# Expert blocks of 32 slots on four column groups, combining sums kept in PSUM for a layer, and a ring of 18 weight units

### Which function is being tuned?

```python
def grouped_moe(h, w_router, b_router, w_gate, w_up, w_down):
    ...
    wts, local = lax.top_k(cand, TOP_K)          # TOP_K = 2
    wts = wts / jnp.sum(wts, axis=-1, keepdims=True)
    e_idx = g_sel[:, None] * EXPERTS_PER_GROUP + local
    ...
    def block_ffn(args):
        xb, e = args
        return (jax.nn.silu(xb @ w_gate[e]) * (xb @ w_up[e])) @ w_down[e]

    ys = lax.map(block_ffn, (xs, block_e)).reshape(cap, D)
    ys = (ys * slot_w[:, None]).astype(h.dtype)
    return jnp.zeros((N + 1, D), h.dtype).at[slot_tok].add(ys)[:N]
```

### What was edited?

Blocks have 32 slots, and a product runs on four column groups of 32 stationary columns, each over 256 outputs. The combining products of all blocks of a layer add up in PSUM banks 0 to 4, which VectorE clears before the first block and reads once after the last. The matrix of the combining product is built by comparison from rows kept for the layer, not by transposes. Six more weight units lie in memory that the mixer uses (`hT`, `big` and the arena); from the second expert on, loads wait for the mixer's end and take 18 units in turn, so that three experts go round the ring twice. The core of the diff:

```diff
-BLK = 64
+BLK = 32
...
-NSLOT = 12
+NBASE, NEXTRA = 12, 6
+NSLOT = NBASE + NEXTRA
 UK = 2
 UQ = KC // UK
+NG = P // BLK
+GW = D // NG
...
+        extra = [hT[:, :, :].rearrange("p a b -> p (a b)")[:, 0:UK * D], big[:, :, :].rearrange("p a b -> p (a b)")[:, 0:UK * D]]
+        extra += [cut("moe", UK * D) for _ in range(NEXTRA - 2)]
...
+        def expert_slot(b, u):
+            return (12 * b + u) % NSLOT
...
+                def expert_load(e, b):
+                    if b == 1:
+                        sp.wait_ge(mix_open, l + 2)
+                    seen = [sp.snap(blk[k]) for k in range(3)]
+                    for u in range(3 * UQ):
+                        s = expert_slot(b, u)
+                        sp.wait_ge(freed[s], unit_uses(s, l, PRE[s], seen[third(s)]))
+                        sp.sem_inc(tick, 1)
+                        sp.dma_start(slot(s), exp_v[u // UQ][bass.ds(l * E + e, 1), u % UQ]
+                                     .rearrange("a p k c -> (a p) k c")).then_inc(loaded[s], 16)
...
-                def half_products(bank, src, s, k):
-                    for nh in range(2):
-                        last = mm(ps[nh * 64:nh * 64 + 64, bank, :], chunk(src, k), ring[:, s, k % UK, nh * 512:nh * 512 + 512],
+                def quarter_products(bank, src, s, k):
+                    for g in range(NG):
+                        last = mm(ps[g * BLK:(g + 1) * BLK, bank, 0:GW], chunk(src, k), slot(s)[:, k % UK, g * GW:(g + 1) * GW],
                                   k == 0, k == KC - 1)
                     return last
 
-                def combine(j):
-                    for hf in range(2):
-                        last = mm(ps[:, PAIR_BANKS[j][hf], 0:T], ysb[hf * 64:hf * 64 + 64, j * P:(j + 1) * P],
-                                  selT[hf * 64:hf * 64 + 64, :], True, True)
+                def combine_prompt():
+                    for j in range(2):
+                        for g in range(NG):
+                            last = mm(acc(2 * g + j), ysb[g * BLK:(g + 1) * BLK, j * P:(j + 1) * P],
+                                      selT[g * BLK:(g + 1) * BLK, 0:SEQ], False, True)
                     return last
 
+                def combine_samples():
+                    for j in range(2):
+                        last = mm(ps[:, SMP_BANK, j * P:(j + 1) * P], ysb[:, j * P:(j + 1) * P], selT_smp, False, True)
+                    return last
...
+                        product(BANK_A, xg, 0).then_inc(V.gate_done, 1)
+                        product(BANK_B, xg, 1, expert_slot(b, UQ - 1)).then_inc(V.up_done, 1)
 
                         pe.wait_ge(V.sel_ready, nn)
-                        pe.reg_add(taken, taken, 2)
-                        pe.wait_ge(V.comb_used, taken)
-                        gather().then_inc(V.gathered, 1)
+                        pe.wait_ge(V.y_copied, nn)
+                        gather(BANK_C).then_inc(V.gathered, 1)
                         pe.wait_ge(V.h_act, nn)
-                        transposes(4, hs).then_inc(V.trans_done, 1)
-                        pe.wait_ge(V.selw_ready, nn)
-                        for t, (t0, m) in enumerate(TILES):
-                            last = tr(ps[:, 6, t0:t0 + m], selw[0:m, t, :], m)
-                        last.then_inc(V.selT_done, 1)
+                        transposes(BANK_A, gs).then_inc(V.trans_done, 1)
+                        pe.wait_ge(V.selT_ready, nn)
+                        combine_samples().then_inc(freed[expert_slot(b, 2 * UQ - 1)], 1)
+                        combine_prompt().then_inc(V.comb_done, 1)
                         pe.wait_ge(V.xrow_copied, nn)
-                        transposes(1, xtok).then_inc(V.xg_trans, 1)
-
+                        transposes(BANK_B, xtok).then_inc(V.xg_trans, 1)
                         pe.wait_ge(V.hT_copied, nn)
...
+                        product(BANK_C, hT2, 2).then_inc(V.down_done, 1)
...
+                v.tensor_copy(slot_row, ps[:, 0:2, 0:T])
+                ech.link(v.tensor_copy(wt_row, ps[:, 2:4, 0:T]))
+                v.memset(ps[:, 0:SMP_BANK + 1, :], 0.0).then_inc(V.comb_done, 1)
                 dve.sem_inc(mix_over, 1)
 
-                def take(j):
-
-                    for c, bank in ((j, PAIR_BANKS[j][0]), (4 + j, PAIR_BANKS[j][1])):
-                        v.scalar_tensor_tensor(xT[:, c, 0:SEQ], ps[:, bank, 0:SEQ], mod[:, M_GT2 + c, 0:1], xT[:, c, 0:SEQ],
-                                               ALU.mult, ALU.add)
-                        last = v.tensor_tensor(rtmp[:, c, :], ps[:, bank, SEQ:T], rtmp[:, c, :], ALU.add)
-                    last.then_inc(V.comb_used, 1)
+                def spread_rows():
+                    return v.scalar_tensor_tensor(selT_two, slot_row, prow, wt_row, ALU.is_equal, ALU.mult)
+
+                def add_rows():
+                    return v.tensor_tensor(selT, selT_two[:, 0, :], selT_two[:, 1, :], ALU.add)
...
```

More of the change, by code:

```diff
@@ L130, in sb @@
             return ctx.enter_context(nc.sbuf_tensor(name, shape, dt))
-        ring = sb("ring", [P, NSLOT, UK, D])
+        ring = sb("ring", [P, NBASE, UK, D])
         xT = sb("xT", [P, KC, T])
@@ L148, in hybrid_step_kernel @@
         slots = sb("slots", [P, 2, 3])
+        slots_next = sb("slots_next", [P, 2, 3])
+        prow = sb("prow", [P, 1])[:, :]
         nsubi = sb("nsubi", [P, E + 1], i32)
@@ L197, in hybrid_step_kernel @@
         vmask = cut("mix", D)
+        s1 = cut("mix", 512)
+        sf = cut("mix", 512)
         cpsum = scs
@@ L219, in hybrid_step_kernel, with slot @@
         S_h = [S_a[:, 0:B * DH], S_a[:, B * DH:], S_b[:, 0:B * DH], S_b[:, B * DH:]]
[L221 to L230, removed]
+        h2tok = cut("moe", 2, D)
+        h2smp = cut("moe", GW)
+        gs = cut("moe", GW)
+        hT2 = cut("moe", GW)
+        xg = cut("moe", GW)
+        xtok = cut("moe", GW)
+        ysb = cut("moe", GW)
         sel = cut("moe", 3, BLK)
-        sel1 = cut("moe", 3, BLK)
-        selw = cut("moe", 3, 2 * BLK)
-        selw1 = cut("moe", 3, 2 * BLK)
+        sel_smp = cut("moe", NG, BLK)
         selT = cut("moe", T)
+        slot_row = cut("moe", 2, T)
+        wt_row = cut("moe", 2, T)
+        extra = [hT[:, :, :].rearrange("p a b -> p (a b)")[:, 0:UK * D], big[:, :, :].rearrange("p a b -> p (a b)")[:, 0:UK * D]]
+        extra += [cut("moe", UK * D) for _ in range(NEXTRA - 2)]
         assert used["moe"] <= cbt_start
+        gsh = arena[:, 2 * D + GW:2 * D + 3 * GW]
+        xgt = arena[:, 2 * D + 3 * GW:2 * D + 5 * GW]
+        sel_two = rt[:, 0:4, :].rearrange("p a b -> p (a b)").rearrange("p (k t s) -> p k t s", k=2, t=3)
+        selT_smp = rt[:, 4:7, :].rearrange("p a b -> p (a b)")[:, 0:NG * NS]
+        selT_two = stat[:, :, :]
+        def slot(s):
+            return ring[:, s] if s < NBASE else extra[s - NBASE].rearrange("p (k d) -> p k d", k=UK)
         HEAD_BANK, VAR_BANK, OUT_BANK = (4, 5, 2, 0), (7, 3, 1, 3), (7, 6, 4, 5)
@@ L241, in hybrid_step_kernel, with acc @@
         X_BANK = (4, 5, 7, 3)
[L242 to L248, removed]
+        SMP_BANK, BANK_A, BANK_B, BANK_C = 4, 5, 6, 7
+        def acc(c):
+            return ps[:, c // 2, (c % 2) * SEQ:(c % 2 + 1) * SEQ]
         def sem(name):
@@ L294, in hybrid_step_kernel, with third, earlier_uses @@
         SETUP = [0 if s >= G_CONV * UQ else 1 for s in range(NSLOT)]
-        PRE = [3 if s >= UQ else 2 for s in range(NSLOT)]
-        LOADS = [PRE[s] + E + SETUP[s] for s in range(NSLOT)]
+        PRE = [0 if s >= NBASE else 3 if s >= UQ else 2 for s in range(NSLOT)]
+        PERIOD, HALF = 3, NEXTRA
+        def third(s):
+            return s // HALF
+        def expert_slot(b, u):
+            return (12 * b + u) % NSLOT
+        def earlier_uses(b, u):
+            return sum(third(expert_slot(a, w)) == third(expert_slot(b, u)) for a in range(b) for w in (0, HALF))
+        USES = [sum(third(expert_slot(e % PERIOD, w)) == k for e in range(E) for w in (0, HALF)) for k in range(3)]
+        LOADS = [PRE[s] + USES[third(s)] + SETUP[s] for s in range(NSLOT)]
         FREE0 = 1
@@ L319, in _ @@
                     sp.dma_start(ring[:, s], mod_v[0, q, :, :, (1 - j) * D:(2 - j) * D]).then_inc(loaded[s], 16)
-            blk = sp.alloc_register("blocks_before")
-            sp.reg_mov(blk, 0)
+            blk = [sp.alloc_register(f"blocks_in_third{k}") for k in range(3)]
+            for k in range(3):
+                sp.reg_mov(blk[k], 0)
             def conv_load(layer, uses):
@@ L334, in _ @@
             for l in range(L):
-                b0 = sp.snap(blk)
+                b0 = [sp.snap(blk[k]) for k in range(2)]
                 for j in (G_QK, G_VG):
@@ L359, in _ @@
                 mod_load(1, 2, l, 5)
[L360 to L368, removed]
+                def expert_load(e, b):
[8 more added lines that the diff above has]
+                                     .rearrange("a p k c -> (a p) k c")).then_inc(loaded[s], 16)
                     sp.wait_ge(routed, l + 1)
```

(144 more changed lines are left out.)

183 lines of the change are left out of this document (56 added, 127 removed).

### What did one profiled run look like?

One profiled execution on the slowest core, in us unless ns is written; L12 is line 12 of the kernel. 1 busy time (PEld: TensorE's weight loads), 2 busy tenths in 40 slices (PEclk: granted clock), 3 DMA queues, 4 the chain that ended last, 5 costly groups with the idle time before them and its releaser, 6 DMA issues.

```text
span 1455.9 us, 20499 instructions
## 1 busy us (share of the span) xinstructions
PE 1381.3 (95%) x7451; PEld 654.3 (45%) x7452; DVE 670.8 (46%) x1955; ACT 241.0 (17%) x400; POOL 92.3 (6%) x142
## 2 busy tenths in 40 slices
PE   6999998999999999999989999899999999999997
PEld 3776653334333333333347766543333333334333
DVE  3597664333333243343346976643333324243343
ACT  2112321111111111111130123211111111111112
POOL 0081010000000000000001610000000000000000
PEclk9999998999999999999999999999999999999999
DMA  9954579999999973999999355799999999899993
GB/s 350 373 219 144 204 254 383 409 410 409 410 409 410 410 307 151 399 410 410 410 414 360 129 188 226 265 383 410 410 410 410 410 410 409 322 394 409 410 409 137
DMA packets 131426, 502.12 MB, mean 345 GB/s; under 512 B 8626, under 2 KB 8946, under 8 KB 131249
## 3 DMA queue, kind: packets, MB, share of 16 engines
q1 hardware_dynamic: 127535, 490.62, 85.5%
q0 software_dynamic: 3456, 10.72, 2.6%
q10 hardware_dynamic: 402, 0.33, 0.1%
HBM read 495.48 MB, written 7.00 MB: 345 GB/s over the span
## 4 chain that ended last, share of the span: by engine, by line
PE 64%; SPq 25%; DMA 5%; issue 2%; DVE 2%; ACT 1%; PEldq 0%; PEld 0%; ACTq 0%; DVEq 0%
PE ps L399 60%; SPq L367 22%; PE ps L402 4%; DMA ring<-in_w_mod 3%; DMA ring<-in_w_exp_up 3%; SPq L379 1%; ACT arena L868 1%; SPq L319 1%; SPq L370 0%; DVE rt L1332 0%; DVE stat L1064 0%; SPq L366 0%; ACT hT L868 0%; DVE stat L1480 0%; DVE hT L1483 0%
## 5 line engine op out<-in xcount | busy, mean ns | idle before, releaser
L399 PE MATMUL ps<-ring,arena 128*64 128x512 f32 x3360 | 755.4, 598 | 22.1 <-DMA ring<-in_w_exp_up 15.7
L399 PEld LDWEIGHTS ps<-ring,arena 128*64 128x64 f32 x3360 | 227.5, 137 | 488.9 <-issue 417.9
L868 ACT ACTIVATE arena<-ps 128x512 f32<-128x512 f32 (+3 forms) x238 | 127.8, 552 | 811.5 <-PE ps L399 723.1
L399 PE MATMUL ps<-hT,ring 128*128 128x288 f32 x1024 | 257.9, 413 | 3.9 <-ACT hT L868 2.6
L1422 DVE SCALAR_TENSOR_TENSOR xT<-ps,mod,xT 128x256 f32<-128x256 f32 x280 | 133.0, 475 | 255.7 <-PE ps L399 255.7
L399 PEld LDWEIGHTS ps<-hT,ring 128*128 128x128 f32 x1024 | 196.3, 193 | 64.4 <-issue 7.7
L399 PE MATMUL ps<-arena 64*128 64x288 f32 (+4 forms) x1656 | 207.2, 401 | 4.5 <-DVE xT L1475 1.7
L399 PEld LDWEIGHTS ps<-arena 64*128 64x128 f32 (+4 forms) x1656 | 117.3, 159 | 128.0 <-issue 99.4
L1159 DVE SCALAR_TENSOR_TENSOR arena<-arena,wcT 128x256 f32<-128x256 f32 x240 | 123.5, 576 | 1.6
L868 ACT ACT_TABLE_LOAD x49 | 62.9, 1283 | 304.4 <-PE ps L399 298.5
L1456 DVE TENSOR_TENSOR arena<-ps,arena 128x512 f32<-128x512 f32 x35 | 24.2, 692 | 167.1 <-PE ps L399 167.1
(11 more groups left out here) (169 smaller groups left out, 527.2 us busy)
## 6 DMA issues: line engine op xcount, KB each, us to landing
ring<-in_w_exp_gate SPq DMA_DIRECT2D x128, 1024.0 KB, 17.0
ring<-in_w_exp_up SPq DMA_DIRECT2D x128, 1024.0 KB, 18.0
ring<-in_w_exp_down SPq DMA_DIRECT2D x128, 1024.0 KB, 18.1
ring<-in_w_mod SPq DMA_DIRECT2D x48, 1024.0 KB, 9.4
ring<-in_w_in SPq DMA_DIRECT2D x24, 1024.0 KB, 22.9
ring<-in_w_out SPq DMA_DIRECT2D x8, 1024.0 KB, 12.6
big<-in_state_ret POOLq DMA_DIRECT2D x4, 512.0 KB, 10.3
arena<-in_state_ret POOLq DMA_DIRECT2D x4, 512.0 KB, 5.1
```

The lines of the kernel that those rows point to most:

```text
L399: return nc.tensor.matmul(out, lhsT, rhs, start=start, stop=stop, skip_group_check=True)
L868: return nc.scalar.activation(out, in_, f, **kw)
```

### What were the times without the change?

| What | Value |
|---|---|
| Times of three runs | 1462.48, 1460.37, 1455.21 us |
| Span of the profiled execution | 1455.9 us |
| TensorE matmuls busy | 1381.3 us, 95% |
| VectorE busy | 670.8 us, 46% |
| ScalarE busy | 241.0 us, 17% |
| DMA moved | 502.12 MB, mean 345 GB/s |
| Chain that ended last | TensorE 64%, SyncE's queue 25%, DMA 5% |

### Faster or slower?

The edit saved 1.1% of the run time.

The changed kernel takes 1442.7 us (median, 1441.71 to 1443.85) against 1461.19 us beside it: a ratio of 0.9889 (95% interval 0.9866 to 0.9911), 18.5 us faster. The span of the profiled execution falls from 1455.9 to 1440.6 us. I had forecast 1415 us.

A forecast was written before the change was run, and what follows sets the result against it. The prediction took the DMA queue loading expert weights to set the expert stage, with TensorE's blocks fitting under it. Its terms summed as 1460 - 42 - 10 + 9 = 1417 us; it forecast 1415 us, range 1380 to 1460.

The forecast's parts named there:

- the pool to win from: Expert stage: DMA transfer lost against 410 GB/s where second blocks hold the full ring, 8.4, 23.8 and 9.4 us, together 42.
- The step that failed: Expert stage's weight ring: 18 units absorb experts of two or three blocks, so the lost 42 us come back.
- The term for the stage starts: Expert stage starts: new rows, clearing five PSUM banks and the second expert's wait for the mixer's end cost 4 to 5 us per layer.
- The term for the stage ends: Expert stage ends: TensorE lags less behind the transfers, saving some 10 us.
- The rest of the arithmetic: Expert stage: about 53 blocks of 32, 0.06 to 0.07 us per half-width product record, 16 to 18 us a block.
- The rival: Expert stage: short records at 0.083 us overlap worse, a block takes 20.5 us, kernel near 1570 us; chance of slower 0.13.

### Why was the prediction half right?

The cause of the measured gain: the transfers of the expert weights, which run at 410 GB/s in both kernels, stand still for about 20 us at experts of several blocks instead of 42 us. It is the ring that does it. With the six extra units left unused and all else of the change kept, the kernel took 1556 us, 6.8% more than before the change.

That the transfers bound the expert stage, and that 42 us of standstill were the pool to win from, was right. The old kernel with only one block for each expert, 82 us less work for TensorE, became 41.5 us faster, and its transfers kept 410 GB/s where the dips had been. The Trainium skill, "DMA: Bandwidth & Descriptors", section "Where 436 GB/s comes from", puts the ceiling of the 16 SBUF ports at 435.2 GB/s. The 410 GB/s that the long stretches of the expert stages hold lies below it, and no run here shows what sets it. The same section of the Trainium skill lets loads from HBM end at about 358 GB/s. This case measures 410 on one core, and the measurement decides.

The step that failed: "18 units absorb experts of two or three blocks: the 42 us come back". An expert's units are freed only in its last block, so its earlier blocks are time in which only the six spare units can be loaded. At 2.56 us a unit they are worth 15.4 us. An expert of two blocks holds the ring for one block, 14.1 us, which fits; an expert of three holds it for up to 28.2 us, which does not. The prediction had a block time (estimated at 16 to 18 us) and a unit time, but this difference was never taken. Three of the 32 experts have three blocks, two of them in a row, and the queue issued nothing for 17 and then 25.7 us around them. With the third blocks alone taken out the kernel fell from a ratio of 0.989 to 0.975 of the old time, 20 us. The difference, 12.8 us, is the most that such an expert can cost and not the rule: 11.4 us went at the second of the two in a row, whose units were there from its first block on, but 4.3 and 4.4 us at the other two. For the first in the row the trace shows why: in its first block TensorE was still waiting for its units, so that transfers ran on.

The term for the stage starts was the right kind and a little small: 4 to 5 us per layer were forecast, and the traces show 4.3 and 6.3 us more than before, since loads into the spare units wait 11 us for the mixer's end after the first expert's units have been issued. With that wait moved ahead of the clearing of PSUM the ratio was 0.983. A part of the loss stayed where TensorE worked on the first expert at its lower clock and so held the units longer (with the early loads 23 to 24 us instead of 18 to 19 from the first spare load to the first freed unit); the prediction left the clock out. The term for the stage ends was too large: of 10 us, 4.4 showed up, all at the end of the kernel, from the last transfer to the end (27.1 to 22.7 us), and none at the end of the first layer, where the next mixer's loads follow.

The rest of the arithmetic held or came out a little high: 52 blocks for an estimated 53, a product record of 0.056 us at full clock for 0.06 to 0.07, a block of 14.1 us for 16 to 18. The rival, in which short records overlap badly and TensorE becomes the bound, was wrong on the price and on the path: with one block for each expert TensorE had 240 us less to do than with at most two, and the time stayed the same (1420.6 and 1421.5 us).

Putting the two misjudged waits right together, by the earlier loads and at most two blocks, gave 1414.7 us, where the forecast had been 1415 (its sum: 1417). So the forecast is about the time of this kernel without its standstills; that the two meet so closely is luck, since that kernel leaves rows out and still loses 5.8 us at a start, and the forecast had the ends 5.6 us too large. The two misses were not of equal weight: third blocks 20 us, the late starts 9 to 11 us.

### What carries over to other kernels?

When a stage streams weights through a ring, ask how long the compute side holds the units without freeing any, and compare that with the time the spare units take to load: the excess is the most that the transfers can stand still, and it arises in each such case by itself, so look at the longest case and not at the mean. Smaller blocks mean more blocks in which nothing is freed; without a longer ring they can cost more than they save. Where the transfers already run at their top rate for most of a stage, a faster engine wins only the dips (here 42 us) and some of what follows the last transfer (here 4 us).

### What was not expected of the hardware?

In the run of the stage a lower clock cost nothing here. Over 300 to 500 us TensorE was granted a mean of 0.88 in the changed kernel and 0.72 with one block for each expert, between its two levels of 1.2 and 2.4 GHz, in stretches in which TensorE waited again and again for units to land; the transfers held 410 GB/s in both. The Trainium skill, "TensorE: Matmul & The Clock Gate", section "HAM oscillation — how this bites in real kernels", tells of the same fall under waits for DMA and counts the slower work as lost time. The fall is in these traces; in the run of the stage the loss is not, since two runs with a clock of 0.825 and 0.930 over the span took the same time, the slower-clocked one with 240 us less work. At the stage starts, where the ring waits for the first expert's blocks, the traces speak for a loss: with the loads let go early, starts with a clock of 0.56 and 0.60 lost 3.2 and 5.8 us of transfer, starts at 0.99 and 1.00 lost 1.7 and none.

The product record on four column groups, 256 columns wide, cost 0.056 us, a quarter of 0.226 us for 512 columns on two groups: halving the columns and doubling the groups lost nothing to the twice as many records. The records of 32x256, whose price of 0.083 us (on 64 stationary columns) I had taken as a warning, cost 13.7 / 192 = 0.071 us in the kernel after, there on 128 stationary columns.
